# Zero matmuls in TensorE's idle places within two attention mixers

**Profile.** The page is one execution under the profiler, slowest core; times in us unless marked ns, Lnnn a source line. Parts: engine busy times, 40 slices in busy tenths (PEclk is TensorE's granted clock), DMA queues, the critical chain, the costliest instruction groups (busy, mean ns, idle before and its releaser), DMA issues. The chain is left out here.

```text
span 2599.5 us, 34555 instructions
## 1 busy us (share of the span) xinstructions
PE 2433.0 (94%) x12230; PEld 2050.8 (79%) x12230; DVE 1375.7 (53%) x2030; ACT 868.9 (33%) x1214; POOL 133.6 (5%) x125
## 2 busy tenths in 40 slices
PE   2999998999889999989999999998899989899998
PEld 1888886888768888879998888886688878788886
DVE  6555445566676554354445555445567666433333
ACT  2333223344443332232223333222344444333321
POOL 2000000211000000001111000000111000000000
PEclk9999998999889999999999999999899989899999
DMA  6555442655435554335555665435677873222232
GB/s 229 178 192 184 138 130 85 198 170 170 151 105 189 185 191 135 113 118 186 187 181 198 192 194 192 130 119 149 188 218 224 220 187 110 81 97 97 97 96 82
DMA packets 134496, 408.54 MB, mean 157 GB/s; under 512 B 16784, under 2 KB 17168, under 8 KB 134288
## 3 DMA queue, kind: packets, MB, share of 16 engines
q1 hardware_dynamic: 121360, 357.16, 45.0%
q0 software_dynamic: 13056, 50.33, 5.2%
HBM read 355.00 MB, written 52.43 MB: 157 GB/s over the span
## 5 line engine op out<-in xcount | busy, mean ns | idle before, releaser
L268 PE MATMUL ps<-h_hi,w_hi 128*128 128x512 f32 x2048 | 821.7, 401 | 41.4 <-DVE h_lo L663 25.1
L263 DVE TENSOR_TENSOR w_lo<-w_raw,w_hi 128x1024 fp32r<-128x1024 f32 (+2 forms) x388 | 471.6, 1216 | 667.1 <-ACT w_hi L259 666.8
L270 PE MATMUL ps<-h_hi,w_lo 128*128 128x512 f32 x2048 | 808.2, 395 | 0.0
L269 PE MATMUL ps<-h_lo,w_hi 128*128 128x512 f32 x2048 | 808.0, 395 | 0.0
L259 ACT CAST w_hi<-w_raw 128x1024 fp32r<-128x1024 f32 (+2 forms) x388 | 395.8, 1020 | 821.0 <-PE ps L270 817.9
L268 PEld LDWEIGHTS ps<-h_hi,w_hi 128*128 128x128 f32 x2048 | 391.7, 191 | 132.5 <-issue 36.2
L270 PEld LDWEIGHTS ps<-h_hi,w_lo 128*128 128x128 f32 x2048 | 390.4, 191 | 84.1
L269 PEld LDWEIGHTS ps<-h_lo,w_hi 128*128 128x128 f32 x2048 | 391.7, 191 | 75.4
L268 PE MATMUL ps<-act_hi,w_hi 128*128 128x512 f32 x704 | 275.5, 391 | 0.0
L270 PE MATMUL ps<-act_hi,w_lo 128*128 128x512 f32 x704 | 274.1, 389 | 0.0
L269 PE MATMUL ps<-act_lo,w_hi 128*128 128x512 f32 x704 | 273.9, 389 | 0.0
(11 more groups left out here) (87 smaller groups left out, 2381.6 us busy)
## 6 DMA issues: line engine op xcount, KB each, us to landing
w_raw<-gate_up SPq DMA_DIRECT2D x176, 512.0 KB, 3.6
ada_raw<-ada SPq DMA_DIRECT2D x160, 512.0 KB, 4.5
w_raw<-down SPq DMA_DIRECT2D x80, 512.0 KB, 3.5
w_raw<-kv_w SPq DMA_DIRECT2D x48, 512.0 KB, 3.6
w_raw<-mixa_w SPq DMA_DIRECT2D x34, 512.0 KB, 3.9
w_raw<-mixb_w SPq DMA_DIRECT2D x34, 512.0 KB, 4.0
kb<-rot_st POOLq DMA_DIRECT2D x12, 1024.0 KB, 5.1
vb<-v_out POOLq DMA_DIRECT2D x12, 1024.0 KB, 4.9
```

The costliest lines, as they stand in the source:

```text
L263: eng.tensor_tensor(w_lo[:, slot, 0:n], w_raw[:, slot, 0:n], w_hi[:, slot, 0:n].bitcast(F32), ALU.subtract).then_inc(w_lo_done[slot], 2)
L268: nc.tensor.matmul(out_ap, l_hi, r_hi, start=start, stop=False, skip_group_check=skip)
L269: nc.tensor.matmul(out_ap, l_hi, r_lo, start=False, stop=False, skip_group_check=skip)
L270: return nc.tensor.matmul(out_ap, l_lo, r_hi, start=False, stop=stop, skip_group_check=skip)
```

**Timings so far.**

- time, median of 3 runs: 2600.2 us (2595.76 to 2600.55)
- profiled execution, span: 2599.5 us (its own time is not listed apart from the span)
- TensorE (PE) busy: 2433.0 us, 94%, 12230 matmuls
- VectorE busy / ScalarE busy: 1375.7 us, 53% / 868.9 us, 33%
- granted TensorE clock, mean over the span: 0.970
- HBM traffic: 157 GB/s over the span

**Reference program.**

```python
def reference(x, c, ...):
    for layer in range(2):
        if layer == 1:
            kv_mod = (silu(c) @ kv_ada_w + kv_ada_b).reshape(B, 2, D)
            kv_bands = shared_kv_bands(modulate(rms_norm(x, kv_norm_g), ...), kv_w, cos, sin)
        mod = (silu(c) @ ada_w[layer] + ada_b[layer]).reshape(B, 3, 3, D)
        x = x + 0.5 * gate0 * swiglu(modulate(rms_norm(x, norm_g[layer, 0]), ...), ...)
        h = modulate(rms_norm(x, norm_g[layer, 1]), mod[:, 1, 0], mod[:, 1, 1])
        if layer == 0:
            y = moba_mixer(h, moba_w_qkv[0], moba_w_o[0], cos, sin)           # mixer A
        else:
            y = dilated_mixer(h, dil_w_q[0], dil_w_o[0], kv_bands, cos, sin)  # mixer B
        x = x + mod[:, 1, 2][:, None, :] * y
        x = x + 0.5 * gate2 * swiglu(modulate(rms_norm(x, norm_g[layer, 2]), ...), ...)
    return rms_norm(x, final_g)
```

**Patch.** A bfloat16 tile of 128 x 512 zeros is set once at the start. At six places of the mixers' code TensorE multiplies it by itself into bank 4, the bank of the scores, n times: in A 14 times between the substeps of group 0 and the first substeps of group 1, 10 times in the epilogues of groups 1 and 2 behind `weigh_v(a, 14)`, 6 times ahead of the last group's attention; in B 52 times behind the first four substeps of group 1, 6 times in the epilogues of groups 1, 2 and 3 between `transpose_p(a, 15)` and `weigh_v(a, 14)`, 13 times ahead of the last group's attention. Nothing reads what they write.

```diff
+WARM_FIRST = {"A": 14, "B": 52}
+WARM_V, WARM_LAST_V, WARM_LAST = 10, 6, {"A": 6, "B": 13}
...
+        idle = sb(ctx, "idle", [P, S], BF16)
...
+        def pe_keep_busy(n, bank=0):
+            for _ in range(n):
+                nc.tensor.matmul(ps[:, bank, :], idle[:, 0:P], idle[:], start=True, stop=True)
...
                 if a is None:
                     for n in range(24):
                         substep(g, n)
+                    if is_a:
+                        pe_keep_busy(WARM_FIRST[layer], 4)
                     for n in range(EARLY):
                         substep(following, n)
+                    if not is_a:
+                        pe_keep_busy(WARM_FIRST[layer], 4)
                     return
...
                 for n in early[:1]:
                     substep(following, n)
                 transpose_p(a, 15)
+                if not is_a:
+                    pe_keep_busy(WARM_LAST_V, 4)
                 weigh_v(a, 14)
+                if is_a and following is not None:
+                    pe_keep_busy(WARM_V, 4)
                 for n in early[1:3]:
                     substep(following, n)
                 weigh_v(a, 15)
...
             wo, a = "wo" + layer, G - 1
+            pe_keep_busy(WARM_LAST[layer], 4)
             for s in range(STEPS):
...
+            nc.vector.memset(idle[:], 0.0).then_inc(setup, 1)
...
-            pe.wait_ge(setup, 2)
+            pe.wait_ge(setup, 3)
```

**Forecast.** The prediction took TensorE as the mixers' limit. It summed 7.5 us gained at first places and last groups, less 6 us lost in epilogues, to 1.5 us faster, 2598.7 us; range 2591 to 2608 us.

**After the run.** The kernel needs nearly the same time, 0.3% more.

| | before | after |
|---|---|---|
| time, median of 6 runs each | 2599.79 us | 2607.39 us (2605.26 to 2608.36) |
| ratio, 95% interval | | 1.003 [1.002, 1.004] |
| profiled execution: span | 2599.5 us | 2603.2 us (its own time 2605.26 us) |
| granted clock, mean | 0.970 | 0.975 |

The change made the kernel 7.6 us slower, although the mean granted clock rose. The two profiled executions differ by only 3.7 us: that of after is the fastest of its six runs, and it was already 2.5 us ahead of that of before when mixer A began, where the code is the same. From there to the end it lost 6.2 us.

What follows compares the result with a forecast made beforehand.

Steps and rivals of the forecast that it cites:

- 14 zeros in A and 52 in B fill a wait almost exactly, 1.7 and 2.8 us gained.: Mixers' first places: zeros fill 3.77 us idle in A, 12.40 us query wait in B; less half clock gains 1.7, 2.8 us.
- In A's epilogues the zeros stand behind the wait, 4.6 us lost.: A's epilogues: 10 zeros stand behind the bank wait, where TensorE has no idle time; twice 2.3 us lost, 4.6.
- At the last groups the waits for softmax and for a load leave room, 1.5 us gained in A and in B.: Last groups of both mixers: waits for softmax and a 3.07 us load leave room; 1.5 us gained each.
- In B's epilogues some 1.4 us lost.: B's groups 1 and 2: the 6 zeros stand behind their wait; some 1.4 us lost.
- the forecast's 0.23 us: Mixers: assumed time of one 512-column zero matmul at the upper clock, twice that at the lower.
- The strongest way to slower: Mixers: DMA loads set when scores start; zeros behind waits, at half clock, cost their full 8 to 10 us: 2608 us.

**Why the prediction was wrong.**

The main cause of the slowdown is the 10 zeros in each of the epilogues of mixer A's groups 1 and 2. They stand in TensorE's program behind the substep that waits 2.79 us for a bank, not ahead of it, so they lengthen a stretch in which TensorE has work. Alone they made the kernel 7.2 us slower (2606.5 beside 2599.3 us; ratio 1.0024 [1.0014, 1.0034], which is 6.2 us); leaving them alone out of the change took its time from 2607.4 to 2602.4 us; and moved ahead of the wait the same zeros made the kernel 3.0 us faster (2596.4 us).

The forecast was 2598.7 us, 1.5 us faster, as a gain of 7.5 us less a loss of 6. Point by point:

- "14 zeros in A and 52 in B fill a wait almost exactly, 1.7 and 2.8 us gained." Right: the traces show 1.66 and 2.70 us, the waits shrank from 3.77 to 0.73 us and from 12.40 to 1.14 us, and the two places alone made the kernel 3.1 us faster (2596.2 us, ratio 0.9987 [0.9978, 0.9996]). In the profiled execution of that kernel A's two epilogues, which had no zeros, lasted 0.8 and 0.6 us longer than before, so part of the gain is given back further on.
- "In A's epilogues the zeros stand behind the wait, 4.6 us lost." The mechanism was right, the size too small: 7.2 us alone, 5.0 us by leaving them out, and 2.88 and 3.34 us at the two places of the trace. In the trace of the whole change the ten zeros of group 1 took 2.17 us (537.09 to 539.26) and those of group 2, more of them at half clock, 2.66 us (600.97 to 603.63). Most of the rest is the half-clock stretch after the wait, which grew: in group 1 the substep, transpositions and products behind the wait took 4.75 us (532.34 to 537.09) where they took 4.04 us before (536.43 to 540.47). The forecast put this at nothing. It goes with zeros that ran earlier in mixer A: with the zeros of the two first places alone, and none in the epilogues, the two epilogues also took 0.8 and 0.6 us longer than before, and with no zeros at all ahead of them they took 9.2 to 9.3 us in three kernels. With the zeros of the epilogues alone the trace shows 2.1 and 3.2 us lost, 5.2 us together. Why the median of the zeros alone is higher than that was not settled; its interval, 3.6 to 8.8 us, holds the forecast 4.6 us too.
- "At the last groups the waits for softmax and for a load leave room, 1.5 us gained in A and in B." This is the step that failed: the waits were taken as room for the zeros, but they hang on the work that the zeros delay. Alone these zeros made the kernel 1.9 us slower (ratio 1.0008 [0.9999, 1.0017]), so a gain of 3 us is excluded; with this one term put right the forecast's own sum gives 3.4 us slower, not 1.5 us faster. In A the zeros delay the first scores by 2.2 to 2.3 us (2.34 us in the whole change, 2.2 alone), and the later 2.95 us wait hangs on those scores through the exponential, the casts and VectorE's order: it moved along (2.96 us) and did not shrink. Even where the zeros brought the clock back, that wait brought it down again. In B they cost 0.2 us in the trace of the kernel that has only the last groups' zeros: the load's 3.07 us wait was filled and the clock came back, but the next softmax wait grew from 0.50 to 1.84 us. In the whole change the 13 zeros ran mostly at half clock, 5.00 us, and the clock fell again at the next softmax wait; the 2.22 us lost there are not shown to be theirs, as kernels with zeros earlier in mixer B and none here lost 2.2 and 2.5 us in this stretch.
- "In B's epilogues some 1.4 us lost." The number was met, 1.5 us both in the trace (1.47 - 0.22 + 0.29) and alone (where the interval holds zero), but by luck: at the forecast's 0.23 us six zeros cost 1.4 us, so it priced one block, while it named those of two groups and the change has three. In the trace the first block cost its full price and the others next to nothing.

From the forecast's 1.5 us faster to the measured 7.6 us slower are 9.1 us. By the medians of the parts run alone 4.9 of them lie at the last groups (1.9 us lost for 3.0 gained), 2.6 in A's epilogues (7.2 for 4.6) and 1.4 at the first places (3.1 gained for 4.5). This split is rough: each median is uncertain by some 2.4 us, and the places act on each other.

The strongest way to slower that the forecast named, that loads and not TensorE set when scores start, with all zeros behind waits at full cost, gave 2608 us. Its number was close, but of its mechanism only a part was there: A's zeros behind waits cost their full time and more, though most of them ran at full clock, and of B's three blocks only the first cost its price. Of its other half one execution gives a sight: with the two first places alone, the slowest of 11 executions (2600.3 us, median 2596.2) waited 3.08 us for the next group's queries, 1.21 us before, and the clock fell again.

The Trainium skill, "TensorE: Matmul & The Clock Gate", section "Back-to-back issue gap", gives for N columns N / 2.4 + 2.5 ns at the upper clock and N / 1.2 ns at the lower, 216 and 427 ns for 512. It calls this the gap of an isolated matmul and states about 131 ns for a stream of weight loads and matmuls with 512 columns. The trace agrees with the first and not with the second, though each zero has its weight load: 0.216 us from zero to zero around 1836 us, 0.427 us around 2108 us. The forecast took 0.23 us from the float32r rows, which changes its sum by less than half a microsecond.

**What to carry to other kernels.**

A filler that is to keep TensorE's clock up has to stand in program order ahead of the instruction that waits, and to be shorter than that wait; in the timeline the bracket of the waiting instruction must shrink by the filler's time, and if it doesn't, the filler is plain added work. A wait further on is no room for a filler if it hangs on what the filler delays: follow it back through the other engines' order first. When several places are changed at once, run each kind alone: here gains of about 3 us and losses of about 10 us were hidden in one number. Then run the rest together as well, since zeros at one place changed what later places took.

**What the hardware showed that was not expected.**

- Matmuls of a tile with nothing but zeros hold the clock as work does: from 1840 to 1845 us, where TensorE ran nothing but zeros, the granted clock was 1.00; before, idle in that stretch, it was 0.50.
- A higher mean granted clock went with a slower kernel, 0.975 and 2607.4 us against 0.970 and 2599.8 us: zeros raise the one as they add to the other.
- The same wait of 2.79 us, in the same code, was followed by more time at half clock where zeros had run earlier in the mixer: A's epilogues took 9.9 to 10.3 us instead of 9.2 to 9.3 without any zeros of their own (four epilogues against six, one execution of each kernel). A filler at one place can so be paid for at another, and one of this size can't be judged from its own place alone.
